# A two-layer mixer network on one core: first-stage loads by pairs of tiles, forgetting scores in two split passes, and a new order of work in both attentions

**Trace summary.** How to read it: one execution, slowest core, us unless ns; L and a number is a source line. 1 busy time by engine, 2 the same in 40 slices (tenths; PEclk the granted TensorE clock), 3 DMA queues, 4 the chain that set the end, 5 groups by cost and what they waited for, 6 DMA issues and landing times.

```text
span 2378.8 us, 25562 instructions
## 1 busy us (share of the span) xinstructions
PE 2231.9 (94%) x10350; PEld 1805.4 (76%) x10350; DVE 1169.7 (49%) x1671; ACT 883.9 (37%) x1350; POOL 856.3 (36%) x378
## 2 busy tenths in 40 slices
PE   3999899978999997999999999999999899999997
PEld 2777678866888886766688888887777788888886
DVE  3575442537766304444446654146665532666501
ACT  3221542234343224343444343254444433434322
POOL 2422334442444442421144444443222234444442
PEclk9997999988999998999999999999999999999999
DMA  3211222321333332211133333332111122333332
GB/s 132 80 54 36 66 64 87 108 74 63 98 98 98 96 94 76 77 39 46 44 95 95 97 96 98 96 107 63 57 43 52 54 72 96 98 98 98 93 98 84
DMA packets 56308, 191.43 MB, mean 80 GB/s; under 512 B 6256, under 2 KB 6400, under 8 KB 56064
## 3 DMA queue, kind: packets, MB, share of 16 engines
q1 hardware_dynamic: 56192, 189.81, 25.5%
HBM read 187.69 MB, written 2.10 MB: 80 GB/s over the span
## 4 chain that ended last, share of the span: by engine, by line
PE 86%; DVE 7%; ACT 3%; DMA 2%; issue 1%; SPq 0%; POOL 0%; ACTq 0%; DVEq 0%
PE ps L540 24%; PE ps L542 24%; PE ps L541 24%; PE ps L887 3%; PE ps L957 2%; DMA RAW<-weights 2%; PE ps L864 2%; PE ps L878 1%; PE ps L587 1%; PE ps L588 1%; PE ps L589 1%; ACT WHI L1031 1%; DVE QRHL L1948 1%; DVE KT L1406 1%; PE ps L671 1%
## 5 line engine op out<-in xcount | busy, mean ns | idle before, releaser
L532 POOL TENSOR_TENSOR WLO<-RAW,WHI 128x1024 fp32r<-128x1024 f32 (+2 forms) x374 | 856.1, 2296 | 1495.0 <-ACT WHI L1031 1494.2
L1031 ACT ACTIVATE WHI<-RAW 128x1024 fp32r<-128x1024 f32 (+2 forms) x374 | 372.0, 1000 | 683.4 <-DMA RAW<-weights 514.0
L540 PE MATMUL ps<-HH,WHI 128*128 128x512 f32 x1200 | 479.5, 400 | 15.3 <-DVE HL L1409 9.1
L541 PE MATMUL ps<-HL,WHI 128*128 128x512 f32 x1200 | 470.2, 392 | 0.0
L542 PE MATMUL ps<-HH,WLO 128*128 128x512 f32 x1200 | 469.9, 392 | 0.0
L540 PEld LDWEIGHTS ps<-HH,WHI 128*128 128x128 f32 x1200 | 227.4, 189 | 70.9 <-issue 22.8
L1409 DVE SCALAR_TENSOR_TENSOR CV<-U,PAR,CV 128x512 f32<-128x512 f32 x264 | 265.2, 1025 | 7.0 <-ACT CV L1233 2.3
L541 PEld LDWEIGHTS ps<-HL,WHI 128*128 128x128 f32 x1200 | 227.5, 190 | 49.5 <-issue 3.4
L542 PEld LDWEIGHTS ps<-HH,WLO 128*128 128x128 f32 x1200 | 227.1, 189 | 48.1
L1406 DVE TENSOR_TENSOR U<-ps,RSTD 128x512 f32<-128x512 f32 x132 | 90.5, 688 | 247.4 <-PE ps L542 224.7
L540 PE MATMUL ps<-ACTH,WHI 128*128 128x512 f32 x528 | 205.4, 389 | 0.0
(11 more groups left out here) (288 smaller groups left out, 3370.1 us busy)
## 6 DMA issues: line engine op xcount, KB each, us to landing
RAW<-weights SPq DMA_DIRECT2D x300, 512.0 KB, 3.5
RAW<-weights SPq DMA_DIRECT2D x48, 384.0 KB, 3.0
RAW<-weights SPq DMA_DIRECT2D x26, 256.0 KB, 2.6
X<-xT SPq DMA_DIRECT2D x1, 2048.0 KB, 10.3
outT<-X SPq DMA_DIRECT2D x8, 256.0 KB, 2.1
RESET<-resets SPq DMA_DIRECT2D x1, 512.0 KB, 11.8
CS<-rope SPq DMA_DIRECT2D x1, 512.0 KB, 3.5
M8F<-masks SPq DMA_DIRECT2D x1, 448.0 KB, 9.0
```

Source lines behind the costliest of these rows:

```text
L532: pool.tensor_tensor(WLO[:, slot, 0:cols], RAW[:, slot, 0:cols], WHI[:, slot, 0:cols].bitcast(F32), ALU.subtract).then_inc(w_lo, 1)
L540: pe.matmul(out, wh, hh, start=first, stop=False)
L541: pe.matmul(out, wh, hl, start=False, stop=False)
L1031: act.activation(WHI[:, slot, 0:cols], RAW[:, slot, 0:cols], ACT.Copy).then_inc(w_hi, 1)
```

**Starting point.**

| | before |
|---|---|
| time, median of 3 runs (range) | 2382.76 us (2382.25 to 2383.23) |
| the profiled execution's own time | 2380.65 us |
| its span | 2378.8 us |
| TensorE busy, matmuls | 2231.9 us (94%) |
| VectorE busy | 1169.7 us (49%) |
| ScalarE busy | 883.9 us (37%) |
| GpSimd busy | 856.3 us (36%) |
| read from HBM | 187.69 MB |

**Computes.**

```python
def fox_mixer(h, w_in, b_f, w_out):
    ...
    q, k, v = qkv[:, :, 0], qkv[:, :, 1], qkv[:, :, 2]      # 16 heads of 64
    logf = jax.nn.log_sigmoid((proj[..., 3 * FOX_WIDTH:] + b_f).astype(jnp.float32))
    cum = jnp.cumsum(logf, axis=1)
    cum_k = jnp.transpose(cum, (0, 2, 1))
    ...
        sc = jnp.einsum('bqhd,bkhd->bhqk', qi, k, preferred_element_type=jnp.float32) * scale
        sc = sc + (jnp.transpose(ci, (0, 2, 1))[..., :, None] - cum_k[:, :, None, :])
        ...
        sc = jnp.where(kpos[None, :] <= qpos[:, None], sc, -jnp.inf)
        p = jax.nn.softmax(sc, axis=-1).astype(v.dtype)
        return jnp.einsum('bhqk,bkhd->bqhd', p, v)
    ...
    return from_blocks(o).reshape(b, s_len, FOX_WIDTH) @ w_out
```

**Modification.** The first stage's constants were loaded ahead of the weights and all engines waited for all of them; now the input comes in four pieces of two tiles, each followed by one weight chunk, and such a chunk holds two blocks of each of four projections, so that TensorE goes through the four in step with the pieces. Sums for the norm, two further projections and the gate's product come after them. In the forgetting attention, queries and keys are kept whole and as float32r parts, and the scores are two float32r products (rounded query with rounded key and the forgetting sums; rounded query with the key's rest, and the query's rest with the key). The sums themselves are split in two parts. The projections keep further ahead and stand at other places, the two heads' weighing is interleaved in a bank of its own, and the last pairs have pieces of the output projection between their steps. In the latent attention, ScalarE's casts and VectorE's order of work change.

The diff, cut to its core:

```diff
+IN_HEAD = ("low", "sk", "k0", "k1")
 UP0_HEAD = ("gate0.0", "val0.0", "gate0.1", "val0.1")
-ODD_BANKS = {"gate0.0": 0, "val0.0": 1, "gate0.1": 2, "val0.1": 3, "gate0.2": 4, "val0.2": 5, "foxf": 0,
+ODD_BANKS = {"low": 0, "sk": 1, "k0": 2, "k1": 3, "q0": 4, "q1": 5,
+             "gate0.0": 0, "val0.0": 1, "gate0.1": 2, "val0.1": 3, "gate0.2": 4, "val0.2": 5, "foxf": 0,
              "fv1.0": 6, "fv1.1": 1, "fv1.2": 2, "fv1.3": 3}
...
-    for name in ("low", "sk", "k0", "k1", "q0", "q1"):
+    for first in range(0, KD, 2):
+        add(*((group, group, first, 2) for group in IN_HEAD))
+    for name in ("q0", "q1"):
         whole(name)
...
-    for p in range(FOX_H // 2):
-        whole(f"fq.{p}")
+    whole("fq.0")
+    whole("fk.0")
+    whole("fq.1")
+    for p in range(1, FOX_H // 2):
         whole(f"fk.{p}")
+        if p + 1 < FOX_H // 2:
+            whole(f"fq.{p + 1}")
...
-        QA = fox("QA", [P, 2, 2, T])
-        KA = fox("KA", [P, 2, 2, T])
+        QA = fox("QA", [P, 2, 2, 2, T], F32R)
+        KA = fox("KA", [P, 2, 2, 2, T], F32R)
+        QFULL = fox("QFULL", [P, T])
+        KFULL = fox("KFULL", [P, T])
...
+            def fetch(c):
                 slot, cols = c % RING, chunk_cols(c)
-                if c >= RING:
-
-                    sp.wait_ge(lin_done, FREED[c - RING])
                 sp.dma_start(RAW[:, slot, 0:cols],
                              weights[c:c + 1, :, 0:cols].rearrange("a p n -> (a p) n")).then_inc(w_in[slot], 16)
+
+            sp.dma_start(PAR[:, 0:PARAM["conv0"]], params[:, 0:PARAM["conv0"]]).then_inc(par_in, 16)
+            for n in range(KD // 2):
+                sp.dma_start(X[:, 2 * n:2 * n + 2, :], xT[:, 2 * n:2 * n + 2, :]).then_inc(x_in[n], 16)
+                fetch(n)
+            sp.dma_start(CON[:, :], consts).then_inc(const_in, 16)
+            sp.dma_start(M16F[:, :], masks16).then_inc(const_in, 16)
+            sp.dma_start(M8F[:, :], masks8).then_inc(const_in, 16)
+            sp.dma_start(GUP[0:16, :], gate_up).then_inc(const_in, 16)
+            sp.dma_start(RESET[:, :], resets).then_inc(const_in, 16)
+            sp.dma_start(PAR[:, PARAM["conv0"]:NPARAM], params[:, PARAM["conv0"]:NPARAM]).then_inc(const_in, 16)
+            sp.dma_start(POOLW[:, :, :], pool_w).then_inc(const_in, 16)
+            for c in range(RING, CHUNKS):
+
+                sp.wait_ge(lin_done, FREED[c - RING])
+                fetch(c)
                 if c == chunk_of("kr"):
 
                     sp.wait_ge(drained, DRAIN["down1.7"])
@@ -604,10 +623,6 @@
...
-            group("low", *H)
-            group("sk", *H)
-            group("k0", *H)
-            group("k1", *H)
-
-            pe.wait_ge(drained, DRAIN["low"])
+            for at in range(KD // 2):
+                for name in IN_HEAD:
+                    part(name, at, *H, by_tile("mixpre"))
+            pe.wait_ge(const_in, 7 * 16)
+            stats("mixpre", 8)
+            group("q0", *H)
+            group("q1", *H)
+
+            pe.wait_ge(drained, DRAIN["k1"])
             for a in range(2):
                 mm = pe.matmul(ps[:, 2 + a, :], GUP[0:16, a * P:(a + 1) * P], FT[0:16, F_LOW, :], start=True, stop=True)
             mm.then_inc(g_l, 1)
-            group("q0", *H)
-            group("q1", *H)
             by_token_scale("mixpre")
...
+            def fox_scores(p, h):
+
+                B, r = 2 + 3 * h, p % 2
+                for i in (3, 2, 0, 1):
+                    bank, col, _ = ROWS[i]
+                    pe.matmul(ps[:, B + bank, col + i * P:col + (i + 1) * P], M16[:, 0:P], M16[:, 2 * P:3 * P],
+                              start=BANK_START[i], stop=False, skip_group_check=True)
+                for tiles in BY_BANK:
+                    for i in tiles:
+                        bank, col, length = ROWS[i]
+                        for m in range(2):
+                            mm = pe.matmul(ps[:, B + bank, col:col + length], QA[:, r, h, m, i * P:(i + 1) * P],
+                                           KA[:, r, h, m, 0:length], start=False, stop=m == 1, skip_group_check=True)
+                    mm.then_inc(a_s, 1)
+
+            def fox_pair(p, r):
                 for h in range(2):
 
                     pe.wait_ge(f_qk, p + 1)
                     pe.wait_ge(f_v, p + 1)
-                    if h == 0:
+                    if h == 1:
                         pe.wait_ge(f_y, p + 1)
-                    causal_scores(2 + 3 * h, [(QA[:, r, h, :], KA[:, r, h, :])], 2)
-                if project:
-                    group(f"fq.{p + 1}", *H)
+                    fox_scores(p, h)
+                if p + 1 < FOX_H // 2:
+                    group(f"fk.{p + 1}", *H)
+                else:
+                    part("foxo.1", 0, *FO_, (f_y, 1), (0, 4))
                 turn(p * 2, 2, FP[:, 0, :])
-                if project:
-                    group(f"fk.{p + 1}", *H)
                 turn(p * 2 + 1, 5, FP[:, 1, :])
-                for h in range(2):
-                    weigh(p * 2 + h, ps[64 * h:64 * h + 64, 2, :], FPT[:, h, :],
-                          lambda j: VST[:, r, j, 64 * h:64 * h + 64])
+                if p + 2 < FOX_H // 2:
+                    group(f"fq.{p + 2}", *H)
+                elif p + 1 < FOX_H // 2:
+                    part("foxo.0", 0, *FO_, (f_y, 1), (0, p))
+                else:
+                    part("foxo.1", 0, *FO_, (f_y, 1), (4, p))
+                    part("foxo.0", 0, *FO_, None, (p - 1, p))
+
+                pe.wait_ge(a_pt, p * 6 + 6)
+                for j in range(NT):
+                    bank, col, length = COLS[j]
+                    for h in range(2):
+                        half = slice(64 * h, 64 * h + 64)
+                        mm = pe.matmul(ps[half, 7, j * P:T], VST[:, r, j, half],
+                                       FPT[:, h, bank * T + col:bank * T + col + length],
+                                       start=j == 0, stop=j == NT - 1)
+                mm.then_inc(a_o, 2)
 
             group("fq.0", *H)
             group("fk.0", *H)
+            group("fq.1", *H)
             for p in range(FOX_H // 2):
-                fox_pair(p, p % 2, p < FOX_H // 2 - 1)
-            for j in range(KD):
-                group(f"foxo.{j}", *FO_, (f_y, 1) if j == 0 else None)
+                fox_pair(p, p % 2)
+            part("foxo.0", 0, *FO_, (f_y, 1), (KD - 1, KD))
+            part("foxo.1", 0, *FO_, None, (KD - 1, KD))
+            for j in range(2, KD):
+                group(f"foxo.{j}", *FO_)
...
-            act.wait_ge(par_in, 16 * 7)
-            act.wait_ge(x_in, 16)
-            for j in range(KD):
-                h_tile(j, j % 2, "mixpre", "mixpre")
-                if j == 1:
-                    casts(3)
+            act.wait_ge(cleared, 1)
+            act.activation(RSTD[:, 0:1], SUMSQ[:, 0:1], ACT.Square).then_inc(warm, 1)
+            act.wait_ge(warm, 1)
+            act.wait_ge(par_in, 16)
+            for n in range(KD // 2):
+                act.wait_ge(x_in[n], 16)
+                for j in (2 * n, 2 * n + 1):
+                    h_tile(j, j % 2, "mixpre", "mixpre", False)
+                casts(n)
+                for j in (2 * n, 2 * n + 1):
+                    square(j, j % 2, tile(X, j), "mixpre")
+            casts(chunk_of("v.0", 0))
             root("mixpre", D, RSTD)
...
+            def query_parts(p):
+
+                product(f"fq.{p}")
+                for h in range(2):
+                    half = slice(64 * h, 64 * h + 64)
+                    last = act.activation(QA[half, p % 2, h, :, :], QFULL[half, :].unsqueeze(1).broadcast_to([64, 2, T]),
+                                          ACT.Copy)
+                last.then_inc(fq_hi, 1)
+
+            def key_parts(p):
+                product(f"fk.{p}")
+                for h in range(2):
+                    half = slice(64 * h, 64 * h + 64)
+                    last = act.activation(KA[half, p % 2, h, 0, :], KFULL[half, :], ACT.Copy)
+                last.then_inc(fk_hi, 1)
+
+            def fox_pair(p, r):
+                ahead = p + 1 < FOX_H // 2
+                casts(chunk_of(f"fk.{min(p + 1, FOX_H // 2 - 1)}") + RING - 1)
                 for h in range(2):
                     softmax_exp(p * 2 + h, h, 2 + 3 * h, FP[:, h, :])
+                if ahead:
+                    query_parts(p + 1)
+                    key_parts(p + 1)
                 for h in range(2):
                     copy_turned(p * 2 + h, 2 + 3 * h, FPT[:, h, :])
+                if ahead:
+                    casts(chunk_of(f"fk.{p + 1}") + RING)
+                    stage_values(p + 1, 1 - r)
                 act.wait_ge(a_o, p * 2 + 2)
                 apart()
-                act.activation(tile(FOH, p), ps[:, 2, :], ACT.Copy).then_inc(a_hi, 1)
+                act.activation(tile(FOH, p), ps[:, 7, :], ACT.Copy).then_inc(a_hi, 1)
 
 
             product("fv1.3")
             stage_values(0, 0)
+            query_parts(0)
+            key_parts(0)
```

(142 more changed lines are left out.)

**Estimate beforehand.** The prediction took TensorE, busy for 94% of the span, to bound the kernel. It summed 22 + 24 + 20 us as 66 to 75 us and forecast 2310 us, between 2288 and 2334.

**After the run.** Faster: a run takes 3.6% less time than it did.

The changed kernel takes 2299.44 us (median; 2295.32 to 2303.77), against 2382.99 us for the kernel before: a ratio of 0.9639, with a 95% interval of 0.9617 to 0.966, or 83.6 us less. The profiled execution's span went from 2378.8 to 2293.5 us, 85.3 us less, at nearly the same mean granted clock (0.978 and 0.980).

What follows compares the result with a forecast made beforehand.

Steps and rivals of the forecast that it cites:

- 22 us at the start: First stage: with two tiles and one chunk loaded first, the first matmul comes at about 12 us, gaining about 22 us.
- 24 us in the forgetting attention: Forgetting attention: shorter scores and no output wait save 30 us over 8 pairs, about 6 us given back.
- 20 us in the latent attention: Latent attention: draining values first removes TensorE's 18.0 us wait before the key projections; with that stage's start, 20 us.
- a wait of some 3 us for the gate: First stage: norm's chain and gate's product lie behind more work, so some 3 us of wait may open before the values.
- Shorter scores: Forgetting attention: two float32r passes take about 1.15 us per head, about 1.5 with masks, saving 2.3 us per pair.
- The wait for a pair's output: Forgetting attention: the 1.5 us wait for the pair's output goes, since the output has its own bank.
- The give-back of 6 us: Forgetting attention: more VectorE and ScalarE work per pair, and weighing waiting for turned copies behind new rounding, cost about 6 us.
- The step that failed: Forgetting attention: interleaved weighing may gain a little on its own; no size was given.

**Why the prediction was right in its range, and where its terms were off.**

The forecast was 2310 us, and 2299.44 us were measured. That it came so near is in part luck. Its three terms, 22 us at the start, 24 us in the forgetting attention and 20 us in the latent attention, add up to 66 us, which would be about 2317 us; the sum was written as 66 to 75 us, with no term behind the upper end. The gain was 83.6 us, and in the two traces the three stages gained 24.4, 40.2 and 21.0 us (the spans differ by 85.3 us).

The main cause is that TensorE, which sets the pace of the kernel, lost idle time in all three stages and got shorter products in the forgetting attention: of the 85.3 us between the two spans, 49.1 us are idle time of TensorE (146.9 down to 97.8) and 36.2 us are less busy time, 29.2 of them by shorter scores and weighing. Nearly half of the gain lies in the forgetting attention, where a middle pair of heads went from 24.02 to 18.74 us, with nothing but TensorE in its chain.

- The start: the first projection was put at about 12 us instead of 38.19 and came at 10.20 us; a wait of some 3 us for the gate was feared and came as 0.7 us. 22 us were forecast, and the first values are drained 24.4 us earlier. With the first stage alone changed, the ratio to the kernel before was 0.9905 (0.9875 to 0.9935).
- Shorter scores, forecast at 2.3 us less per pair: 2.08 us. With the scores put back to one float32 product they took 4.98 instead of 3.31 us, and the span rose by 8.8 us, since idle time elsewhere in the first and the last pairs took up a part. The other 0.41 us per pair may go with the masks, which no longer alternate with the score products; that was not tested alone.
- The wait for a pair's output, forecast at 1.5 us per pair and as wholly gone: 1.58 us, and gone, though it stood between pairs and so seven times and not eight. With TensorE made to wait for the output ahead of the first head's scores again, the pairs took 10.2 us more from the first output to the last.
- The give-back of 6 us, for more work on VectorE and ScalarE: they did get more, 32.7 and 24.6 us over the whole kernel, but only some 2 us of it came back, as idle time of TensorE at the stage's two ends (6.5 us in place of 4.5, the waits between pairs apart). A middle pair has no wait at all; the longer roundings run under the two projections that now stand between scores and weighing.
- The step that failed is the weighing, said to gain "a little on its own" and left out of the sum. It was the mis-sized term: alternating the two heads' matmuls took a pair's weighing from 3.87 to 2.30 us, 12.6 us in eight pairs. With the same matmuls put back head by head, and nothing else changed, it took 3.86 us and the span rose by 12.5 us. This term and the smaller give-back are most of why the stage gained 40.2 us instead of 24.
- The latent attention, forecast at 20 us with the start of that stage: 21.0 us from its first scores to the last head, so the size was right, but not by the forecast's route alone. The 18.0 us of TensorE's wait ahead of the key projections went as forecast, but 3.8 us of it came back ahead of the values, and all idle time of the stage fell by 13.8 us. The other 7.2 us are shorter matmuls at a granted clock of 1.00 in place of 0.98, which the forecast did not have. With VectorE's former order within the pairs put back, a wait of 17.3 us was there again, the clock was 0.98 and the span rose by 19.7 us. The start of the stage, which was counted in, gave nothing that shows.

With one thing undone at a time, weighing, scores, output wait and latent order are worth 12.5, 8.8, 10.2 and 19.7 us; with the start's 24.4 us that is 75.6 of 85.3 us. The 3.3 us of idle time that took up a part of the longer scores, and the 0.41 us in eight pairs that may be the masks', 3.3 us, are most of the rest. What remains, 3.1 us, was not tested singly.

**What to carry to other kernels.**

Where an output fills only 64 of 128 partitions, alternate the matmuls of two such outputs rather than finish one and then the other: here that alone took the same matmuls from 3.86 to 2.30 us. Where the engine that sets the pace waits for a drained bank, follow the drain's engine back through its program order. Here a drain that stood behind work of a third engine passed on that engine's wait for a load that only the next pair needed, and a reordering on VectorE alone was worth 19.7 us. And before charging added roundings on other engines to the path, look at what stands between producer and consumer on the pacing engine; here two projections of 5.5 us each hid them in every middle pair.

**What the runs showed of the hardware that was not expected.**

Alternating 128-row matmuls into the two halves of the output partitions overlapped even for plain float32 operands: eight matmuls, sixteen records of the trace, took 2.30 us in place of 3.86 us.

Here waits cost more than their own length. In the latent attention the 1391 matmuls between the same two points took 262.0 us of busy time before, with 19.5 us of idle time and a granted clock of 0.98, and 254.8 us in the changed kernel, with 5.7 us of idle time and a clock of 1.00. With VectorE's former order put back alone, idle time (19.3 us), clock (0.98) and busy time (261.1 us) all went back.

The same instructions can run at another clock in another execution. Up to the forgetting attention, the kernel with the output wait put back is the changed kernel, instruction for instruction. TensorE in the stretch from 100 to 160 us, first of the changed kernel, then of that one (busy time of each engine, then granted clock, DMA share, GB/s):

```profile
100.00:160.00 60.00, 53.99 (x428) 46.31 (x427) 43.81 (x59) 11.91 (x13) 15.54 (x6) 1.00 0.18 54
```

```profile
100.00:160.00 60.00, 55.01 (x324) 49.36 (x323) 36.58 (x38) 10.79 (x12) 9.85 (x5) 0.74 0.12 38
```

In the second, part of the stretch ran at 1.2 instead of 2.4 GHz (the granted clock was 0.50 from 120 to 140 us), 324 matmuls were done in place of 428, and the loss was 14.2 us by the first forgetting output. The kernel before with the new first stage alone had 0.70 from 100 to 130 us and 0.79 from 130 to 160. In both of these TensorE has small matmuls there, with waits for VectorE between them, and had been granted 1.00 from 100 to 110 us, with as much to do there as in the changed kernel (7.9 us busy in the one and 7.9 in the other, 7.7 in the changed kernel). What decides between the two courses was not found. Whole times that differ with the mean clock are not new with the change: seven executions of the kernel before on one chip took 2382.89 to 2394.2 us, at 0.977 to 0.972. Whether the change in the first stage moved the odds is not shown. The loss is as large as some of the effects measured here, so the stages were compared as well as the spans.
